# Slots, queue and order of the loads in the w1_down stage, and the loads of two norm gains

**Profiler page.** One profiled execution on the slowest core, in us unless ns is written; L12 is line 12 of the kernel. 1 busy time (PEld: TensorE's weight loads), 2 busy tenths in 40 slices (PEclk: granted clock), 3 DMA queues, 4 the chain that ended last, 5 costly groups with the idle time before them and its releaser, 6 DMA issues. The chain is left out here.

```text
span 1078.7 us, 12057 instructions; the slowest of 8 cores (1061.3 to 1078.7 us)
## 1 busy us (share of the span) xinstructions
PE 991.9 (92%) x4479; PEld 805.3 (75%) x4479; DVE 689.3 (64%) x872; ACT 450.8 (42%) x683; POOL 421.9 (39%) x218
## 2 busy tenths in 40 slices
PE   4778999999999999997798999999999998869986
PEld 3656888888888888885677888788778888637765
DVE  4887877667767766652694657762788625438553
ACT  6644342433434243231343333732346433547554
POOL 4466876366546636321354305300000005014654
PEclk9989999999999999999899999999999999979999
DMA  7004334224133332388934334303224107996990
GB/s 233 1 23 114 106 129 133 72 88 147 59 115 120 108 98 88 109 244 289 291 105 106 95 101 127 107 2 98 84 78 151 27 1 138 296 312 188 312 312 29
DMA packets 100779, 141.28 MB, mean 131 GB/s; under 512 B 20497, under 2 KB 68818, under 8 KB 99314
## 3 DMA queue, kind: packets, MB, share of 16 engines
q1 hardware_dynamic: 100530, 140.35, 43.3%
q0 software_dynamic: 192, 0.16, 0.1%
HBM read 119.69 MB, written 20.81 MB: 130 GB/s over the span
## 5 line engine op out<-in xcount | busy, mean ns | idle before, releaser
L89 PE MATMUL bank<-b_hi,a_w_hi 128*128 128x512 f32 x616 | 244.0, 396 | 18.1 <-DVE b_lo L530 10.0
L91 PE MATMUL bank<-b_hi,a_w_lo 128*128 128x512 f32 x616 | 242.4, 393 | 0.0
L90 PE MATMUL bank<-b_lo,a_w_hi 128*128 128x512 f32 x616 | 242.3, 393 | 0.0
L89 PEld LDWEIGHTS bank<-b_hi,a_w_hi 128*128 128x128 f32 x616 | 117.1, 190 | 48.0 <-issue 11.5
L89 PE MATMUL bank<-down_hi,act_hi 128*128 128x512 f32 x308 | 122.4, 398 | 20.5 <-DVE down_lo L807 11.0
L91 PEld LDWEIGHTS bank<-b_hi,a_w_lo 128*128 128x128 f32 x616 | 117.2, 190 | 24.6
L90 PEld LDWEIGHTS bank<-b_lo,a_w_hi 128*128 128x128 f32 x616 | 117.5, 191 | 24.2
L783 POOL TENSOR_TENSOR down_sum<-down,down 128x1024 f32<-128x1024 f32 (+1 forms) x30 | 74.3, 2477 | 132.8 <-DVE down_lo L807 118.2
L91 PE MATMUL bank<-down_hi,act_lo 128*128 128x512 f32 x308 | 122.0, 396 | 0.0
L90 PE MATMUL bank<-down_lo,act_hi 128*128 128x512 f32 x308 | 121.9, 396 | 0.0
L281 DVE TENSOR_TENSOR a_w_lo<-a_w_sum,a_w_hi 128x512 fp32r<-128x512 f32 x110 | 115.7, 1056 | 6.7 <-ACT a_w_hi L274 6.7
(11 more groups left out here) (278 smaller groups left out, 1767.0 us busy)
## 6 DMA issues: line engine op xcount, KB each, us to landing
raw_act<-act_scratch SPq DMA_DIRECT2D x35, 512.0 KB, 4.1
act_scratch<-act_sums SPq DMA_DIRECT2D x11, 1280.0 KB, 5.0
proj_raw<-w_in SPq DMA_DIRECT2D x48, 256.0 KB, 5.0
raw_gate<-w_gate SPq DMA_DIRECT2D x11, 1024.0 KB, 7.4
raw_up<-w_up SPq DMA_DIRECT2D x11, 1024.0 KB, 7.7
f_raw<-w_gate SPq DMA_DIRECT2D x11, 1024.0 KB, 13.3
f_raw<-w_up SPq DMA_DIRECT2D x11, 1024.0 KB, 16.5
f_down<-w_down SPq DMA_DIRECT2D x11, 1024.0 KB, 11.8
```

What stands on the lines that cost most here:

```text
L89: pe.matmul(out, w_hi, r_hi, start=first, stop=False)
L90: pe.matmul(out, w_hi, r_lo, start=False, stop=False)
L91: return pe.matmul(out, w_lo, r_hi, start=False, stop=last)
```

**Starting point.**

| | us |
|---|---|
| three executions | 1142.17, 1094.60, 1078.47 |
| median | 1094.6 |
| the profiled execution's own time | 1080.52 |
| its span on the slowest core (core 1) | 1078.7 |
| spans of the eight cores | 1061.3 to 1078.7 |
| busy on that core: TensorE, VectorE, ScalarE, GpSimd | 991.9, 689.3, 450.8, 421.9 |

**Computes.**

```python
def rmsnorm(x, g):
    y = x * lax.rsqrt(jnp.mean(x * x, axis=-1, keepdims=True) + EPS)
    return y * g

def swiglu(x, w_gate, w_up, w_down):
    return (jax.nn.silu(x @ w_gate) * (x @ w_up)) @ w_down

x = x + 0.5 * swiglu(rmsnorm(x, norm_ffn1), w1_gate, w1_up, w1_down)
proj = rmsnorm(x, norm_mix) @ w_in
...
x = x + jnp.concatenate([y_ml, y_na], axis=-1) @ w_out
x = x + 0.5 * swiglu(rmsnorm(x, norm_ffn2), w2_gate, w2_up, w2_down)
x = rmsnorm(x, norm_final)
```

**Modification.** The w1_down stage gets five slots for activations in place of two, at new addresses. SyncE issues the loads of steps 0 to 5, the blocks of w1_down and the tiles of x in another order, each behind the block product that frees its place; from step 6 on ScalarE issues the loads of activations, four steps ahead of the one that it splits. The squares of the mix norm's first half go to `own_scaled`, one tile after another, and no longer to the place that the new slots take. The feed-forward gain of the last stage is loaded on SyncE's queue ahead of w_out, with a semaphore of its own; the final norm's weights keep their place in the order of loads and are waited for where they are used. The hunks left out only pass the names along.

```diff
@@ -323,15 +323,6 @@
                     load_weights(sp, s + 2)
                 if m == 0 and a:
                     store_act(sp, a - 1)
-
-        sp.wait_ge(product_done, PLACE[MATS - 2, NPROD - 1] + 1)
-        for k in range(down.RAW_A):
-            down.load_act(sp, k)
-        down.load_block(sp, A22, 0)
-        sp.wait_ge(product_done, PLACE[MATS - 1, 2] + 1)
-        down.load_block(sp, A22, 1)
-        sp.wait_ge(product_done, PLACE[MATS - 1, 3] + 1)
-        down.load_block(sp, A22, 2)
@@ -696,14 +687,14 @@
             for n, (_, _, goes) in enumerate(PRODUCTS)}
     GROUPS = tuple((a, min(a + 2, PAIRS_F)) for a in range(0, PAIRS_F, 2))
     STEPS = [(q, g) for q in range(NPROD) for g in range((PAIRS_F + 1) // 2)]
-    RAW_A, RING_A, RING_B, RING_SUM = 2, 3, 2, 2
+    RAW_A, RING_A, RING_B, RING_SUM = 5, 3, 2, 2
     TILES = BANK // P
     PIECES = (slice(0, 2), slice(2, 8), slice(8, PAIRS_F))
 
     def __init__(self, mem, w_down, act_dram):
         sem = lambda s: mem.semaphore(f"d_{s}")
         pair = [P, 2, BANK]
-        self.raw_act = [mem.at(f"raw_act{i}", at, pair) for i, at in enumerate((175, 179))]
+        self.raw_act = [mem.at(f"raw_act{i}", at, pair) for i, at in enumerate((175, 179, 159, 163, 167))]
@@ -944,9 +935,9 @@
     x = sh.x
     h_hi, h_lo = mem.at("h_hi", 39, [P, KD, T], F32R), mem.at("h_lo", 71, [P, KD, T], F32R)
 
-    junk = [mem.at("junk0", 159, [P, 4, 2, BANK]),
-            mem.at("junk1", 71, [P, 4, 2, T])]
     own_scaled = mem.at("own_scaled", 155, [P, D])
+    junk = mem.at("junk1", 71, [P, 4, 2, T])
+    squares_at = lambda t: own_scaled[:].rearrange("p (a d) -> p a d", a=2) if t < 4 else junk[:, t % 4, :, BANK:]
@@ -1081,25 +1072,34 @@
             for t in tiles:
                 sp.dma_start(x[:, t, :], x_dram[t * P:(t + 1) * P, :]).then_inc(x_loaded[t // 4], 16)
 
-        for k in range(down.RAW_A, len(down.STEPS)):
-            if k == 5:
-                first.store_act(sp, PAIRS_F - 1)
-            down.load_act(sp, k)
-            if k == 2:
-                sp.wait_ge(first.product_done, len(SEQUENCE))
-                down.load_block(sp, A12, 0)
-                down.load_block(sp, A12, 1)
-            if k == 3:
-                down.load_block(sp, A12, 2)
-                load_x((4, 5))
-            if k == 4:
-                load_x((6, 7))
-            if k == 5:
+        made = lambda s, n: sp.wait_ge(first.product_done, PLACE[s, n] + 1)
+        made(MATS - 2, NPROD - 1)
+        down.load_act(sp, 0)
+        down.load_act(sp, 1)
+        down.load_block(sp, A22, 0)
+        made(MATS - 1, 1)
+        load_x(range(4, TT))
+        made(MATS - 1, 2)
+        down.load_block(sp, A22, 1)
+        down.load_act(sp, 2)
+        made(MATS - 1, 4)
+        down.load_act(sp, 3)
+        down.load_block(sp, A22, 2)
+        down.load_block(sp, A12, 0)
+        down.load_block(sp, A12, 1)
+        made(MATS - 1, NPROD - 1)
+        down.load_act(sp, 4)
+        down.load_block(sp, A12, 2)
+        first.store_act(sp, PAIRS_F - 1)
+        down.load_act(sp, down.RAW_A)
+        for k in range(down.RAW_A + 1, len(down.STEPS)):
+            sp.wait_ge(down.a_ready, k - down.RAW_A + 1)
+            if k == 7:
                 for piece in range(len(down.PIECES)):
                     down.load_block(sp, A11, piece)
-            if k in (7, 8):
-                load_x((0, 1) if k == 7 else (2, 3))
-            if k == 9:
+            if k in (8, 9):
+                load_x((0, 1) if k == 8 else (2, 3))
+            if k == 11:
@@ -1159,7 +1159,9 @@
         def norm_statistics(half):
             for t in range(4 * half, 4 * half + 4):
                 act.wait_ge(added, down.evicted(5, down.TILES - 1) if half == 0 else down.evicted(6, t % 4))
-                act.activation(junk[half][:, t % 4, :, -BANK:], x[:, t].rearrange("p (a d) -> p a d", a=2), ACT.Square,
+                if 0 < t < 4:
+                    act.wait_ge(squared, t)
+                act.activation(squares_at(t), x[:, t].rearrange("p (a d) -> p a d", a=2), ACT.Square,
                                accum_out=sumsq[:, t:t + 1]).then_inc(squared, 1)
@@ -1209,6 +1211,9 @@
 
         act.wait_ge(first.product_done, PLACE[MATS - 1, 3] + 1)
         for k, (q, g) in enumerate(down.STEPS):
+            ahead = k + down.RAW_A - 1
+            if down.RAW_A < ahead < len(down.STEPS):
+                down.load_act(act, ahead)
             down.high(act, k)
@@ -1645,6 +1650,7 @@
                                  ap=[[1, GRID_W], [width, ROWS * SLOTS], [1, GRID_W]])).then_inc(bias_loaded[h // 2], 16)
         sp.dma_start(gn[:].rearrange("p h e -> p (h e)"), gn_dram.rearrange("o h e -> (o h e)").partition_broadcast(P))\
           .then_inc(gn_loaded, 16)
+        prefetch.ffn_gain(sp)
         prefetch.mix_weights(sp)
@@ -1966,6 +1975,10 @@
         self.down_view = w_down.rearrange("o (f p) d -> p (o f) d", p=P)
         self.mix_view = w_out.rearrange("o (k p) c -> p (o k) c", p=P)
 
+    def ffn_gain(self, sp):
+        with self.nc.allow_non_contiguous_dma(reason="a gain per partition"):
+            sp.dma_start(self.gain[:], self.gain_view).then_inc(self.gain_loaded, 16)
+
     def mix_weights(self, sp):
         for half in range(HALVES):
@@ -2037,9 +2050,7 @@
     def sync(sp):
         for name in mixed_in.y_ready:
             sp.wait_ge(*name)
-        with nc.allow_non_contiguous_dma(reason="a gain per partition"):
-            sp.dma_start(gain[:], ffn_gain.rearrange("o (k p) -> p (o k)", p=P)).then_inc(small_loaded, 16)
-        sp.dma_start(g_all[:], final_gain.rearrange("o d -> (o d)").partition_broadcast(P)).then_inc(small_loaded, 16)
+        sp.dma_start(g_all[:], final_gain.rearrange("o d -> (o d)").partition_broadcast(P)).then_inc(final_loaded, 16)
         for c in range(RING, COUNT):
             sp.wait_ge(w_ready, 2 * (c - RING + 1))
@@ -2082,7 +2093,7 @@
             act.wait_ge(*name)
         high_down(0)
         act.activation(stats["warm"][:, 0:1], ident[:, 0:1], ACT.Sqrt)
-        act.wait_ge(small_loaded, 32)
+        act.wait_ge(weights.gain_loaded, 16)
@@ -2153,7 +2164,7 @@
             dve.scalar_tensor_tensor(out=part, in0=y_bank(half)[:], scalar=0.5, in1=part, op0=ALU.mult, op1=ALU.add)\
                .then_inc(added, 1)
         rstd(1)
-        dve.wait_ge(small_loaded, 32)
+        dve.wait_ge(final_loaded, 16)
         for half in range(HALVES):
             cols = slice(half * BANK, (half + 1) * BANK)
```

More of the change, by code:

```diff
@@ L1951, with __init__ @@
     RING = 3
-    def __init__(self, mem, w_out, w_gate, w_up, w_down):
+    def __init__(self, mem, w_out, w_gate, w_up, w_down, norm_gain):
         sem = lambda s: mem.semaphore(f"f_{s}")
+        self.gain, self.gain_loaded = mem.at("f_gain", 1, [P, KD]), sem("gain_loaded")
+        self.gain_view = norm_gain.rearrange("o (k p) -> p (o k)", p=P)
+        self.nc = mem.nc
         self.mix = mem.at("w_out", 69, [P, KD, D])
@@ L2003, in weights, with finish @@
             self.load_down(sp, c)
-def finish(nc, mem, x, mixed_in, weights, ffn_gain, final_gain, out_dram, stored, ident, banks):
+def finish(nc, mem, x, mixed_in, weights, final_gain, out_dram, stored, ident, banks):
     sem = lambda s: mem.semaphore(f"f_{s}")
@@ L2019, in finish @@
     g_all = mem.at("final_g", 65, [P, D])
-    gain = mem.at("f_gain", 1, [P, KD])
+    gain = weights.gain
     stats = {n: mem.at(f"f_{n}", 1.0625 + 0.03125 * i, [P, 2]) for i, n in enumerate("sumsq meansq root rstd warm".split())}
@@ L2023, in finish @@
     rms = stats["rstd"][:, 0:1]
-    small_loaded, mixed, added, squared, mean_ready, root_ready, rstd_ready = (
-        sem(s) for s in "small mixed added squared mean root rstd".split())
+    final_loaded, mixed, added, squared, mean_ready, root_ready, rstd_ready = (
+        sem(s) for s in "final_loaded mixed added squared mean root rstd".split())
     turned, h_high, h_ready = sem("turned"), sem("h_high"), sem("h_ready")
@@ L2249, in build_program @@
     mem.clear_semaphores()
-    weights = Prefetch(mem, w_out, w2_gate, w2_up, w2_down)
+    weights = Prefetch(mem, w_out, w2_gate, w2_up, w2_down, norm_ffn2)
     mixers = mix(nc, mem, sh, units, rpb, gn, ident, banks, weights)
-    last = finish(nc, mem, sh.x, mixers, weights, norm_ffn2, norm_final, out, out_stored, ident, banks)
+    last = finish(nc, mem, sh.x, mixers, weights, norm_final, out, out_stored, ident, banks)
     run(nc, mixers, last)
```

**Forecast.** It took waits for loads, not TensorE, to bound both stretches: 15 us (w1_down) + 9 (gain) - 2 (costs) = 22 us, from the profiled 1080 to about 1058; predicted 1060 us, range 1047 to 1084.

**After the run.**

| | before | after |
|---|---|---|
| median of 20 executions, us | 1091.93 | 1078.42 |
| fastest, slowest | 1073.78, 1190.93 | 1059.51, 1145.35 |
| profiled execution: span of the slowest core | 1078.7 | 1057.7 |
| spans of the eight cores | 1061.3 to 1078.7 | 1045.6 to 1057.7 |

The account below looks back on a forecast made before the run.

Parts of the forecast that it names:

- should land before their turn. That removes about 14 us: Head of the w1_down stage: activations of the next steps arrive in time, removing about 14 us of TensorE waiting.
- 15 with the clock: Head of the w1_down stage: 14 us plus 1.6 and 1 to 2 us for the clock, taken as 15 us.
- Five slots and a queue of their own: w1_down stage: more slots, a separate queue and earlier loads free activations from waiting behind weights and x; about 14 us.
- The feed-forward gain, 9 us: Start of the last stage: gain loaded long before, so the stage starts about 10 us earlier, 9 us kept.
- Costs of 2 us for ScalarE's issues, the ordered squares and the earlier small load: New costs, also counting ScalarE's wait for VectorE's previous split: about 2 us taken off the gain.
- That transfers, not their order, bound both stretches: Rival for both stretches: only some 10 us come back, 1072 us; chance 0.31 for any result within 2%.

**Why the prediction was wrong in size and right in its places.**

The forecast was 1060 us, 3.2% below the median of 1094.6 us known then; its sum was 22 us off the profiled execution of 1080 us. Measured were 1.4%, about 15 us. The direction was right, and so were both places; one term of the sum was about twice its size. The gain came in halves: on the mean core the w1_down stage fell from 229.7 to 221.3 us, and the wait at the start of the last stage from 17.0 to 9.2 us. The main cause of the missing 7 us is the order of the early loads: with the activations of steps 6 to 8 loaded on SyncE's queue behind those of step 5 and nothing else altered, the stage took 213.8 us. That the profiled execution after took 1059.5 us, the forecast's number, is luck: the slowest core of the profile before stood 10.1 us above the mean of its cores, that of the one after 4.7 us, and the mean core gained 15.6 us, not 22.

- **The activations "should land before their turn. That removes about 14 us", 15 with the clock.** This is the step that failed. The stage gave 8.4 us. TensorE's waits at its head fell from 13.3 to 6.3 us as a mean of the cores, and what the matmuls that ran there at the lower clock cost more, from 4.1 to 2.4 us. The idle time ahead of step 6 went, that ahead of step 5 stayed and grew. Step 5 is the first whose activations the previous stage has only just stored: its load waits for that store of 1280 KB, and the store landed 27.2 us into the stage before and 27.6 us after. The prediction named it and charged it at about 2 us (14 us and 2.6 to 3.6 for the clock, taken as 15), because it took the free slots as a gain for every step; in the trace of before the store took 12.5 to 14.7 us. Loads issued earlier go out ahead of it: 1.5 MB of activations for steps 6 to 8 and 2 MB of x, none of which is used before step 5. With the three activations loaded behind step 5's, the store took 5.5 to 7.7 us to land instead of 10.6 to 13.3, the waits fell to 1.7 us and the stage to 213.8 us; with x alone moved there, the store took 8.6 to 10.5 us and the stage 215.7 us (mean of six cores). So the 15 us were there (229.7 less 213.8 is 15.9), and the change's order gave up half of them. Which of the added slots and the new order brought the 8.4 us was not tried apart.
- **"Five slots and a queue of their own".** The queue of its own was not what helped. With steps 6 to 8 on SyncE's queue, still ahead of the store, TensorE stood idle for 6.3 to 7.1 us ahead of step 5 and the stage took 221.9 us, as in the change (221.3). The Trainium skill, "DMA: Bandwidth & Descriptors", section "Issuing engines are not separate DMA queues", says that transfers from all issuing engines interleave on the same 16 DMA engines, and that using several saves issue time alone. The traces agree: the store took 13.2 us to land with those loads on SyncE's queue and 12.0 us with them on ScalarE's, as a mean of eight cores, against 6.6 us with them behind it.
- **The feed-forward gain, 9 us.** Right within 2 us. The kernel before with this part alone took 0.9925 of its time (0.9860 to 0.9989), about 8 us less. The 10.4 us that the prediction read for issue and transfer were the transfer alone, and not all removable: transposes and the split of h follow the residual in any case, so the wait fell by 7.8 us. In the whole change the stretch behind it is 1.0 us longer, with the transfers busy 0.97 to 1.02 of the time; on core 0 ScalarE's wait for w2 grew from 17.1 to 25.6 us. Whether that is lasting is open: with the gain alone the stretch was 1.1 us shorter than before, and over all the kernels compared it took 96.8 to 99.3 us.
- **Costs of 2 us for ScalarE's issues, the ordered squares and the earlier small load.** No row shows them: the stretch between the two places became 0.4 us shorter. They were not tried by themselves.
- **"That transfers, not their order, bound both stretches".** Not so in the w1_down stage: with the same bytes in another order it took 213.8 us. Moved too far, the bytes make the next wait: with x behind the load of step 8 as well, VectorE waited 4.1 us for it on core 0 and the stage took 215.3 us. That kernel took 0.9737 of the time before, with an interval (0.9638 to 0.9836) that leaves open whether it is 2% faster.

**What to carry to other kernels.**

When more slots let loads go out earlier, list what the DMA engines must finish before the next stall can end, and price every early load as a delay of that: here 1.5 MB ahead of one store cost 7.5 to 8.1 us of a stage (221.3 and 221.9 us against 213.8), on either queue. A store that is read back at once was the most urgent transfer of its stretch here, and the load behind it inherited its wait: price it from the trace of before. Compare means of all cores when a profile shows only the slowest one: here the slowest cores suggested 21 us where 15 were gained.

**What the runs showed of the hardware.**

The store of 1280 KB took 4.8 to 5.4 us to land with neither x nor the activations of steps 6 to 8 loaded ahead of it, 5.5 to 7.7 us with x ahead, 8.6 to 10.5 us with the activations ahead, 10.6 to 13.3 us with both, and 15.0 to 17.6 us with both and x close in front of it. With both it depended little on whether the activations were loaded on ScalarE's queue (10.6 to 13.3 us) or on SyncE's (12.4 to 13.8 us).

TensorE's granted clock stayed at 1.00 through the head of the stage on a core whose longest wait was 0.73 us (steps 6 to 8 behind step 5). On core 0 of the changed kernel it showed 0.74 over the 20 us that hold a wait of 7.0 us, as a mean of its two levels, 1.2 and 2.4 GHz; 12 matmuls are counted in 5 us at the lower level and 24 at the upper one, and that cost 2.3 us of matmuls beside the wait.

GpSimd's last sum of the activations and VectorE's splits took longer beside each other. The timeline of GpSimd, core 0, before, with VectorE idle until 484.75 us:

```profile
483.17 1.29 POOL L366 TENSOR_TENSOR act_sums<-up_acc 128x512 f32<-128x512 f32 x1
```

and after, with VectorE at work from 485.83 to 491.47 us, and one of its splits there, which takes 1.22 us with GpSimd idle:

```profile
488.13 2.26 POOL L357 TENSOR_TENSOR act_sums<-up_acc 128x512 f32<-128x512 f32 x1
```

```profile
485.83 3.42 DVE L794 TENSOR_TENSOR act_lo<-raw_act,act_hi 128x1024 fp32r<-128x1024 f32 x1
```

All cores fit: after, the sum took 2.26 to 2.28 us on each of the eight, with VectorE at work when it began; before, 1.28 to 1.29 us on the six where VectorE was idle. On the other two before, the operation that began second was the longer one: on core 2 the split began at 478.61 us and the sum, from 478.94, took 2.27 us; on core 5 the sum began at 480.21 us and took 1.28, and the split, from 480.45, took 2.13 us. No run isolated it.
